# Pace of the key and value expansions in the last attention head of a hybrid decoder layer

**Trace summary.** One profiled execution on the slowest core, in us unless ns is written; L12 is line 12 of the kernel. 1 busy time (PEld: TensorE's weight loads), 2 busy tenths in 40 slices (PEclk: granted clock), 3 DMA queues, 4 the chain that ended last, 5 costly groups with the idle time before them and its releaser, 6 DMA issues.

```text
span 3080.5 us, 62555 instructions; the slowest of 8 cores (3075.0 to 3080.5 us)
## 1 busy us (share of the span) xinstructions
PE 2989.6 (97%) x25397; PEld 1794.6 (58%) x25760; DVE 1053.6 (34%) x1859; ACT 1046.4 (34%) x1273; POOL 533.5 (17%) x689
## 2 busy tenths in 40 slices
PE   6999999999999999999999999999999999999998
PEld 3555577777777777777755454444444444444444
DVE  5544444444444444344430023134142111111114
ACT  5676645545544554545421031121110000000012
POOL 1000233333333333333301110000000000000010
PEclk9999999999999999999999999999999999999999
DMA  9877200000000000000288872445444444444485
GB/s 150 134 128 124 52 9 16 16 16 16 16 15 9 9 9 9 9 9 9 58 146 141 144 117 48 76 76 97 75 82 68 77 76 76 76 76 78 78 171 171
DMA packets 50538, 212.22 MB, mean 69 GB/s; under 512 B 5970, under 2 KB 6226, under 8 KB 46930
## 3 DMA queue, kind: packets, MB, share of 16 engines
q0 software_dynamic: 42192, 178.21, 35.1%
q1 hardware_dynamic: 8066, 29.99, 3.3%
HBM read 377.98 MB, written 8.39 MB: 125 GB/s over the span
## 4 chain that ended last, share of the span: by engine, by line
PE 94%; issue 2%; DMA 2%; DVE 1%; POOL 1%; ACT 0%; DVEq 0%; POOLq 0%; ACTq 0%
PE ps L961 35%; PE ps L808 9%; PE ps L864 8%; PE ps L802 7%; PE ps L897 7%; PE ps L708 6%; PE ps L858 5%; PE ps L1075 4%; PE ps L1132 4%; PE ps L1027 2%; DMA AR<-xaT 2%; PE ps L709 1%; PE ps L1015 1%; PE ps L987 1%; PE ps L999 1%
## 5 line engine op out<-in xcount | busy, mean ns | idle before, releaser
L961 PE MATMUL ps<-AR 128*128 128x512 bf16 x4977 | 1098.6, 380 | 6.2 <-issue 0.4
L961 PEld LDWEIGHTS ps<-AR 128*128 128x128 bf16 x5088 | 498.0, 98 | 597.8 <-issue 4.8
L1249 ACT ACTIVATE AR<-ps 128x1024 bf16<-128x1024 f32 x520 | 513.3, 1022 | 529.2 <-PE ps L864 485.1
L1542 DVE CAST AR<-ps 128x512 bf16<-128x512 f32 x251 | 173.7, 693 | 380.0 <-PE ps L802 362.9
L808 PE MATMUL ps<-AR 128*128 128x512 bf16 x1109 | 283.9, 378 | 15.7 <-issue 2.6
L897 PE MATMUL ps<-AR 128*128 128x129 bf16 x4160 | 293.9, 220 | 0.2
L708 PE MATMUL ps<-AR 128*128 128x512 bf16 x977 | 252.7, 385 | 19.4 <-DMA AR<-xaT 19.3
L802 PEld LDWEIGHTS ps<-AR 128*128 128x128 bf16 x4096 | 237.6, 97 | 55.7 <-issue 44.4
L897 PEld LDWEIGHTS ps<-AR 128*128 128x128 bf16 x4160 | 259.3, 97 | 18.1 <-issue 0.6
L802 PE MATMUL ps<-AR 128*128 128x128 bf16 x4096 | 267.2, 219 | 0.1
L1343 ACT ACTIVATE AR<-ps,smallc 128x1024 f32<-128x1024 f32 x48 | 53.5, 1114 | 605.6 <-PE ps L961 605.5
(11 more groups left out here) (169 smaller groups left out, 2519.6 us busy)
## 6 DMA issues: line engine op xcount, KB each, us to landing
AR<-wts POOLq DMA_DIRECT2D x256, 512.0 KB, 6.0
AR<-xaT POOLq DMA_DIRECT2D x14, 2048.0 KB, 17.1
AR<-xoT SPq DMA_DIRECT2D x16, 512.0 KB, 5.6
AR<-xo SPq DMA_DIRECT2D x8, 1024.0 KB, 9.7
y<-AR SPq DMA_DIRECT2D x16, 512.0 KB, 5.0
AR<-xaT POOLq DMA_DIRECT2D x8, 512.0 KB, 29.5
AR<-xqT POOLq DMA_DIRECT2D x2, 2048.0 KB, 16.3
AR<-rows SPq DMA_DIRECT2D x12, 256.0 KB, 7.7
```

What stands on the lines that cost most here:

```text
L961: ins = e.matmul(ps[:, b + half, :], w3[:, k, :], act(k)[:, half * 512:(half + 1) * 512], start=(k == 0), stop=(k == 15))
L1249: e.activation(out=pT_of(g), in_=ps[:, sb_:sb_ + 2, :], func=AF.Exp).then_inc(s["exp"], 1)
L1542: e.tensor_copy(out=vaug[:, tt * 4:(tt + 1) * 4, 0:128], in_=ps[:, u["bank"], :].rearrange("p (a b) -> p a b", a=4)).then_inc(s["dve_out"], 1)
```

**Starting point.**

- time, median of 3: 3082.92 us (3082.3 to 3464.41)
- profiled execution: its time, its span: 3082.31 us, 3080.5 us
- cores in that execution: 3075.0 to 3080.5 us, granted clock 0.994 to 0.997
- TensorE matmul busy: 2989.6 us, 97% of the span
- VectorE, ScalarE, GpSimd busy: 34%, 34%, 17%
- scores' rotary part (L858), idle before it: 16.8 us, of which 5.1 us until ScalarE's exponential (L1249)
- DMA: 212.22 MB, mean 69 GB/s

**Computes.**

```python
def hybrid_layer(x, mem, ...):            # x (1, 8192, 2048) float32, mem (1, 256, 2048)
    h = rmsnorm(x, g_pre)
    u, v, z_a, c_q, c_kv, k_rope, z_b, q_m, z_m = split(h @ w_in)
    y_a = chunked_spatial_gating(u, v, ...) * silu(z_a)
    y_b = latent_attention(c_q, c_kv, k_rope, ...) * silu(z_b)
    y_m = memory_attention(q_m, mem, ...) * silu(z_m)
    p = einsum('bsnc,ncd->bsnd', stack([y_a, y_b, y_m], 2), w_branch)
    gates = sigmoid(h @ w_gate + b_gate)
    return x + rmsnorm(sum(gates * p, axis=2) @ w_out, g_post)

def latent_attention(c_q, c_kv, ...):     # 16 heads, latents of 512
    q = (rmsnorm(c_q) @ w_uq)             # 128 plain + 64 rotary per head
    k_nope, v = split((rmsnorm(c_kv) @ w_ukv))   # 128 + 128 per head
    # causal softmax over 8192 keys, scale 192 ** -0.5, out (8192, 16 * 128)
```

**Modification.**

`due(g)` gives the number of half units that must be done at step g. Before, positions past the start of the last head count 1.3 times; after, they count once, as in the other heads. By the formula, over the groups that end at steps 488, 491, 494, 497, 500 and 503 the units are 4, 4, 4, 5, 3, 0 before and 3, 3, 4, 3, 3, 4 after. No unit is added or removed. `last_exp` stays the last unit, which now stands in the group that ends at step 503 in place of 500.

```diff
         def due(g):
             x = 8 * (g + 1)
             base = 260 * (NHEAD - 1)
             if x > base:
-                x = base + (x - base) * 1.3
+                x = base + (x - base) * 1.0
             return min(len(parts), int((x + 126) * 72 / 260))
```

**After the run.** Run time stayed within half a per cent, up by 0.39%.

| | before | after |
|---|---|---|
| time, median | 3082.34 us (6 runs) | 3094.05 us (6 runs) |
| ratio | | 1.0039, 95% interval 1.0028 to 1.005 |
| profiled execution: its time, its span | 3082.31, 3080.5 us | 3094.92, 3093.1 us |
| spans of the cores | 3075.0 to 3080.5 us | 3087.5 to 3093.1 us |

The kernel is slower by 11.7 us (3094.05 - 3082.34), 0.4%. That is outside the predicted range of 3081.5 to 3090 us, on the side that was forecast. The medians are over all executions, slow ones included, and the ratios over the fast ones alone. All cores lose, so core 0, whose rows stand ahead of the prediction, can be compared with itself (3080.5 us before, 3090.4 us after).

What follows compares the result with a forecast made beforehand. It took TensorE, busy 97% of the span, to bound the attention; 1.3 us gained against a 2.5 to 7 us wait for own x gave a net loss of 1 to 6, taken as 3: 3082.9 + 3 = 3086 us, range 3081.5 to 3090.

Steps and rivals of the forecast that it cites:

- the side that was forecast: Whole kernel: slower, by 1 to 6 us net of the gain, 3 us taken; within 2% given 0.98.
- how much later the last load lands: Loads of own x before the first z_b projection: last one lands 3.5 to 8 us later, TensorE waits 2.5 to 7 us.
- the sharing with GpSimd's loads: DMA engines, full from 1532 to 1557 us: GpSimd's weight and memory loads take their share while x comes late.
- how much later the loads are issued: End of the expansions: four units take about 4 us, so the nine loads are issued near 1531 us instead of 1527.03.
- GpSimd's loads do not wait for the last unit: GpSimd's weight and memory loads: not held by the last expansion unit, so they take their share of the DMA engines.
- the forecast 1531 us: Issue time of the nine loads of own x after the change, against 1527.03 us before.
- the forecast 1558.8: Time in us when TensorE needs the last activation with the 1.3 us gained; about 1560.1 without.
- the gain of 1.3 us: Attention group ending at step 503: its new units remove one TensorE wait of 1.26 us.
- four waits for ScalarE: TensorE's waits in the attention where no expansions stand between the scores: 5.1 us in all, at most 1.3 us each.
- Enough to cover ScalarE: Earlier attention groups: they keep at least three units each, said to suffice to cover ScalarE.

**Why the prediction was wrong.**

**What was right.** It named as the cause that nine loads of the core's own x are issued later, because the last expansion releases them, and that the first z_b projection then waits for the last activation made of them. That is the main cause of the measured loss. With the loads alone delayed by 4.1 us and the expansions left as they were, the kernel took 3094.89 us against 3084.58 us for the kernel before on that chip; the change itself took 3094.05 us against 3082.34. With the changed pace and six of the nine loads released earlier it took 3086.08 us, not distinguishable from before (ratio 1.0003, 0.999 to 1.0015).

**The step that failed: how much later the last load lands.** The prediction took 3.5 to 8 us, and of the resulting loss of 1 to 6 us it chose 3. On the profiled core 0 the last activation started 10.6 us later (1556.56 to 1567.20 us), 11.6 us later against a mark, a step of VectorE ahead of all that the change moves (1493.37 us before, 1492.37 after), and TensorE waited 9.4 us there and 12.1 us on the slowest core. The error was to carry the delay of the issue nearly one to one to the landing, and to name the sharing with GpSimd's loads without a price for it. Alone, one load of x takes 1.8 us; beside GpSimd's loads it took 6.0 us. GpSimd's loads start with the same steps of the attention in both kernels, and their packets flow from about 1541 us before and 1540 after. By then 6.5 loads of x were through before the change and only 4.5 after it:

```
before  1541 + (9 - 6.5) x 6.0 = 1556 us   (last activation 1556.56)
after   1540 + (9 - 4.5) x 6.0 = 1567 us   (last activation 1567.20)
```

The 6.0 us are read from these same two stretches, so this is the account of the loss and no test of it. A load that no longer gets through alone costs 6.0 us in place of 1.8, and two loads make the 12 us. The kernel with the loads alone delayed gives the test: on its slowest core 637 packets of x, 4.4 loads, were through by 1545 us, when GpSimd's began to flow. That gives 1545 + 4.6 x 6.0 = 1573 us, and the last activation started at 1572.03.

The Trainium skill, "DMA: Bandwidth & Descriptors", section "Queues, rings and completion order", says that each DMA engine takes turns between the queues that have work, one packet at a time. This case agrees: 282 and 299 packets of the two queues in the same ten microseconds. A packet of GpSimd's queue took 1.9 times as long, so by that rule x has 1 / 2.9 of the time, and a load of 1.8 us would take 5.2 us, an estimate. The first two loads that VectorE waited for came 4.8 us apart; over the whole stretch it was 6.0.

**A step that was right by luck: how much later the loads are issued.** The prediction said that four units now stand where none stood, that they take about 4 us, and that the last unit ends that much later. But over the groups that end at steps 488 to 503 both kernels do the same 20 units, and the last unit is the last of them in both. What stands ahead of it in addition is the attention's own work of one more group, which took 4.0 us from 1523.07 to 1527.11 us on core 0, a new wait of 0.3 us included, and the other new wait of 0.8 us. Against the mark the issue came 5.0 us later. It fell on the forecast 1531 us because this core ran 1.0 us ahead in that execution. In the same way TensorE needed the last activation at 1559.27 us, near the forecast 1558.8, but against the mark that is 1560.3, where it would be without any gain. The prediction's remark that GpSimd's loads do not wait for the last unit holds for the outcome, though three weight loads do have that wait: they stand behind a wait for step 506, which comes later.

**Where the steep part may end.** Held 6.2 us longer still, with the expansions as before, the kernel took 3101.45 us: 6.6 us more, after 10.3 us for the first 4.1. The likely reason is that the loads of x are by then the last to end, so that more delay only moves the end of all the work: in the changed kernel the last load of x lands when the engines fall idle near 1566 us. One run at one more delay does not show this by itself, as the wait had also moved in part to masks of the attention.

**That sharing is the lever** is shown by holding GpSimd's loads back in the changed kernel until thirteen activations were written: x needed 20 us from issue to the last activation instead of 36.2, and TensorE's wait for it vanished. The time was still 3091.14 us, since the memory tokens came late in their turn, and TensorE waited 10.0 us for them.

**A smaller miss: the gain of 1.3 us.** One of four waits for ScalarE, 1.26 us, did go. But taking units out of earlier groups was not free, as the prediction had it. "Enough to cover ScalarE" was true, and the scores then ran into GpSimd's window copy (0.83 us) and a copy of VectorE (0.29 us). The three leave 0.1 us, and against the mark TensorE reached the z_b projections no earlier than before.

**What was left out: the clock.** While TensorE stood, its granted clock fell from 1.00 to 0.64 and to 0.50, the lower of its levels, 1.2 GHz. The eight products that ended the wait took 3.57 us; the eight before it took 1.89 at full clock. For core 0 up to the z_b projections this gives, against the mark, 0.1 us of later arrival (1557.38 in place of 1558.30, with the 1.0 us ahead taken out), + 9.36 us of wait, + 1.68 us of slow products = 11.1 us. The next projection started 1578.53 - 1568.38 = 10.15 us later, 11.15 against the mark, and the kernel lost 11.7.

**What stays open** is in part why the cores differ so. With the loads alone delayed, the cores that passed 720 to 783 packets of x in the 9.5 us after the issue waited 2.0 to 6.2 us, and those that passed 566 to 616 waited 7.9 to 11.0. So the wait goes with the pace of x ahead of GpSimd's loads. Why that pace differs from core to core, no run here shows.

**What to carry to other kernels.**

When a transfer is issued later into queues that will fill, do not shift its landing by the delay: count how many transfers still get through alone, price those and the ones that share each by their own rate, and look where all the queued work ends. Compare two profiles against a step that the change does not move, and not by the span's clock alone. A plan that shifts work on a saturated engine also shifts every event that hangs on its last item; releasing each buffer by the last reader of that buffer, and not by the last of the whole phase, takes that coupling away. Before an in-order engine waits for a transfer, look at what stands behind that wait: masks of the attention stood behind an activation, and a late load stopped TensorE far from where the data were used.

**What was not expected of the hardware.**

- A load of 512 KB took 1.8 us of the sixteen engines alone and 6.0 us beside GpSimd's loads with a cast. It had a third and not a half of the engines' time: the queues passed about as many packets (299 and 282 in ten microseconds), and one of GpSimd's took 1.9 times as long.
- TensorE's granted clock was 0.50 from 1567 to 1572 us after a wait of 9.4 us, and the two products of 128 columns behind it took 0.42 us in place of 0.28.
- With the loads alone delayed by 4.1 us, the eight cores waited 2.0 to 11.0 us for the same load in one execution, with spans of 3078.8 to 3093.2 us. In the 9.5 us after the issue they had passed 783 down to 566 packets of it.
